# Stores of the first value and key blocks issued by ScalarE, with four staging tiles, in a hybrid decoder layer

**Trace summary.** One profiled execution on the slowest core, in us unless ns is written; L12 is line 12 of the kernel. 1 busy time (PEld: TensorE's weight loads), 2 busy tenths in 40 slices (PEclk: granted clock), 3 DMA queues, 4 the chain that ended last, 5 costly groups with the idle time before them and its releaser, 6 DMA issues.

```text
span 1882.2 us, 35831 instructions; the slowest of 8 cores (1856.3 to 1882.2 us)
## 1 busy us (share of the span) xinstructions
PE 1689.3 (90%) x11208; PEld 788.8 (42%) x11208; DVE 1137.3 (60%) x1502; ACT 847.4 (45%) x1537; POOL 229.9 (12%) x477
## 2 busy tenths in 40 slices
PE   3988978878777899999999999999999999999993
PEld 1433434434454444444444444444444434444441
DVE  3864444646554557388378468558648728837735
ACT  3522214434776555255265345345435515526422
POOL 2332210000110101001001001010110100100001
PEclk9999998979887999999999999999999999999997
DMA  9688775666866465866957867776777695795551
GB/s 271 114 124 134 130 163 118 133 134 126 170 121 173 151 186 120 286 168 196 272 166 217 237 198 219 202 220 222 189 247 219 162 280 171 191 270 159 162 174 45
DMA packets 258084, 340.74 MB, mean 181 GB/s; under 512 B 111856, under 2 KB 139760, under 8 KB 256432
## 3 DMA queue, kind: packets, MB, share of 16 engines
q1 hardware_dynamic: 245712, 303.35, 56.0%
q0 software_dynamic: 11360, 33.00, 12.4%
q10 hardware_dynamic: 832, 2.10, 0.4%
HBM read 325.63 MB, written 51.77 MB: 201 GB/s over the span
## 4 chain that ended last, share of the span: by engine, by line
PE 59%; DVE 11%; issue 10%; DMA 9%; ACT 7%; SPq 3%; POOL 0%; DVEq 0%; ACTq 0%; POOLq 0%
PE ps L729 20%; PE ps L740 12%; PE ps L469 6%; PE ps L703 4%; PE ps L465 4%; DMA ring<-tape 3%; PE ps L655 3%; PE ps L558 2%; DVE cacc L1291 2%; DMA vscr<-vst 2%; PE ps L578 2%; PE ps L619 2%; ACT abuf L979 2%; DVE cacc L1294 2%; DVE gT L1311 2%
## 5 line engine op out<-in xcount | busy, mean ns | idle before, releaser
L729 PE MATMUL ps<-CC,ring 128*128 128x512 bf16 x2816 | 628.0, 380 | 20.0 <-DVE gT L1311 9.2
L729 PEld LDWEIGHTS ps<-CC,ring 128*128 128x128 bf16 x2816 | 273.8, 98 | 360.4 <-issue 36.7
L740 PE MATMUL ps<-ring,gT 128*128 128x512 bf16 x1408 | 311.6, 379 | 10.3 <-DMA ring<-tape 9.0
L989 ACT ACTIVATE cacc<-cacc 128x512 f32<-128x512 f32 x176 | 110.9, 630 | 313.0 <-DVE cacc L1294 313.0
L740 PEld LDWEIGHTS ps<-ring,gT 128*128 128x128 bf16 x1408 | 134.8, 98 | 184.6 <-issue 30.6
L1291 DVE SCALAR_TENSOR_TENSOR cacc<-abuf,cwb,cacc 128x512 f32<-128x512 f32 x176 | 131.9, 749 | 110.7 <-ACT cacc L982 110.5
L895 ACT ACTIVATE junk<-x,mvr 128x1024 bf16<-128x1024 f32 x96 | 109.5, 1141 | 196.3 <-POOL mvr L1422 196.3
L1311 DVE TENSOR_TENSOR gT<-cacc,ps 128x512 bf16<-128x512 f32 x176 | 120.5, 684 | 72.6 <-ACT cacc L989 65.0
L920 ACT ACTIVATE PT<-ps 128x1024 bf16<-128x1024 f32 (+1 forms) x124 | 122.4, 1012 | 76.8 <-PE ps L558 76.1
L979 ACT COPY abuf<-ps 128x512 f32<-128x512 f32 x176 | 101.8, 578 | 114.8 <-PE ps L729 114.8
L1237 DVE SCALAR_TENSOR_TENSOR x<-x,ps 128x1024 f32<-128x1024 f32 x32 | 37.8, 1219 | 184.9 <-PE ps L740 184.9
(11 more groups left out here) (140 smaller groups left out, 1888.0 us busy)
## 6 DMA issues: line engine op xcount, KB each, us to landing
ring<-tape SPq DMA_DIRECT2D x648, 256.0 KB, 3.9
wog<-tape SPq DMA_DIRECT2D x112, 256.0 KB, 5.8
tape<-wch POOLq DMA_DIRECT2D x84, 256.0 KB, 5.5
x<-x SPq DMA_DIRECT2D x32, 512.0 KB, 4.7
out<-x SPq DMA_DIRECT2D x32, 512.0 KB, 3.1
qkscr<-qst SPq DMA_DIRECT2D x64, 128.0 KB, 5.0
stage<-xT SPq DMA_DIRECT2D x14, 512.0 KB, 13.0
vscr<-vst SPq DMA_DIRECT2D x32, 128.0 KB, 4.4
```

The costliest lines, as they stand in the source:

```text
L729: ins = pe.matmul(ps[:, 2 * half + f % 2, :], lhsT=ring[m % NR][:, 128 * kc:128 * (kc + 1)], rhs=CC[:, kc, 512 * w:512 * (w + 1)], start=( ...
L740: ins = pe.matmul(ps[:, down_bank(tt) + hf, :], lhsT=gT[:, f, 128 * tt:128 * (tt + 1)], rhs=ring[m % NR][:, 512 * hf:512 * (hf + 1)], star ...
```

**Old kernel.**

| | before |
|---|---|
| median of 3 runs | 1900.24 us (1891.13 to 2014.8) |
| profiled execution | 1883.81 us |
| its span (slowest core) | 1882.2 us (cores 1856.3 to 1882.2) |
| TensorE matmul busy | 1689.3 us, 90% |
| VectorE busy | 1137.3 us, 60% |
| ScalarE busy | 847.4 us, 45% |
| GpSimd busy | 229.9 us, 12% |
| DMA traffic | 340.74 MB, mean 181 GB/s |
| store of a 128x512 value tile, issue to landing | 4.4 us median |

**Reference program.**

```python
h = x @ w_in                                  # q | k | v of 8 heads of 64, u | z of 8 groups of 64
q, k = rope(q, positions), rope(k, positions) # first 16 of 64 dims
attn = dilated_attention(q, k, v)             # (window, dilation) (128,1) (512,4) (2048,16), merged by denominators
gm   = gelu(u) * (W_s[g] @ LN(gelu(z)) + b)   # chunks of 128 rows, lower triangle
x = LN1(alpha * x + concat(attn, gm) @ w_o)
x = LN2(alpha * x + w_down(gelu(dwconv3(x @ w_a)) * (x @ w_b)))
x = LN3(alpha * x + sigmoid(x @ w_g + b_g) * (p @ w_p))
# x: (8, 4096, 1024) f32, D_FF 2816
```

**Patch.** ScalarE issues the stores of the values, and of the six plain query and key chunks, of blocks 0 to 3, each right behind its eviction; SyncE keeps those of the rotary chunks 3 and 7. The values have four staging tiles in place of two. In block 3 the queries and keys are projected ahead of the values. The far masks are loaded in stage one, where VectorE waits for them after its first five late evictions and not before. The blocks 5 to 7 of x are loaded one step earlier (block 7 in two halves), and GpSimd's first loads start after another cast. SyncE loads the rotary tables for block 4 after the keys of block 3. Conversions of weights by GpSimd between projections end six projections sooner.

```diff
-    vst = [... 163 * KB + KB * i) for i in range(2)]
+    vst = [... (163, 164, 8, 9)[i] * KB) for i in range(4)]
...
-            PROJ += [("v", t8, c) for c in range(4)] + [("qk", t8, c) for c in PLAIN]
+            vs, qks = [("v", t8, c) for c in range(4)], [("qk", t8, c) for c in PLAIN]
+            PROJ += qks + vs if t8 == 3 else vs + qks
...
+    def chunk_rows(t8, c):
+        rows = qkscr[c // 4, t8].rearrange("(h d) t -> d h t", d=64)
+        k = c % 4
+        return rows[0:32, 4 * k:4 * k + 4, :] if k < 2 else rows[16 * k:16 * (k + 1), :, :]
...                                                   # TensorE, block (q, k, v)
-                project(("v", t8, 0))
-                spatial(chunks[1])
-                project(("v", t8, 1))
-                project(("v", t8, 2))
-                spatial(chunks[2])
-                project(("v", t8, 3))
-                for c in PLAIN:
-                    project(("qk", t8, c))
-                    if c == 0:
-                        spatial(chunks[3])
+                units = [key for key in PROJ if key[0] in ("v", "qk") and key[1] == t8]
+                for n, key in enumerate(units):
+                    project(key)
+                    if n in (0, 2, 4):
+                        spatial(chunks[n // 2 + 1])
...                                                   # ScalarE, evictions
-                if i >= 2:
-                    act.wait_ge(s_vst[i % 2], 16 * (i // 2))
-                act.copy(out=vst[i % 2][:], in_=ps[:, bank, :]).then_inc(s_ev, 1)
+                if i >= 4:
+                    act.wait_ge(s_vst[i % 4], 16 * (i // 4))
+                act.copy(out=vst[i % 4][:], in_=ps[:, bank, :]).then_inc(s_ev, 1)
+                act.wait_ge(s_ev, m + 1)
+                act.dma_start(out=vscr[:, 128 * i:128 * (i + 1), :].rearrange("h p c -> p h c"),
+                              in_=vst[i % 4][:].rearrange("p (h c) -> p h c", h=4)).then_inc(s_vst[i % 4], 16)
...
+                act.wait_ge(s_ev, m + 1)
+                act.dma_start(out=chunk_rows(t8, c), in_=qst[c][:]).then_inc(s_qst[c // 4], 16)
...                                                   # VectorE, ahead of attention
-        dve.wait_ge(s_mfar, 16)
         for n in range(FILL):
             late(n)
+        dve.wait_ge(s_mfar, 16)
...                                                   # GpSimd
-        pool.wait_ge(s_ctv, 2)
+        cast_wait(pool, 9)
...
             if t8 == 1:
                 load_xT(4)
+                pool.wait_ge(s_wsm, 1)
+                pool.dma_start(out=mfar[:].rearrange("p d u k -> p (d u) k"), in_=mfar_d).then_inc(s_mfar, 16)
                 load_wqk(ROPE, s_wrope)
                 pool.dma_start(out=wv[:], in_=wv_d).then_inc(s_wv, 16)
             elif t8 == 2:
                 cast_wait(pool, len(PIECES) - 1)
                 load_wqk(PLAIN, s_wqk)
+                load_xT(5)
             elif t8 == 3:
-                load_xT(5)
-            if 4 <= t8 < 6:
-                load_xT(t8 + 2)
-        convert_between(PLACE[("z", 7, 3)], len(PROJ))
+                load_xT(6)
+            elif t8 in (4, 5):
+                load_xT(7, (4 * (t8 - 4),))
+        convert_between(PLACE[("z", 7, 3)], len(PROJ) - 6)
         pool.wait_ge(s_cg, 32)
-        pool.dma_start(out=mfar[:].rearrange("p d u k -> p (d u) k"), in_=mfar_d).then_inc(s_mfar, 16)
...                                                   # SyncE
         for t8 in range(4):
-            store_value(t8, 0)
-            store_value(t8, 1)
-            store_value(t8, 2)
             store_chunk(t8, 3)
-            store_value(t8, 3)
             store_chunk(t8, 7)
-            load_tables(t8 + 1)
-            for c in (0, 1, 2, 4):
-                store_chunk(t8, c)
+            if t8 < 3:
+                load_tables(t8 + 1)
             load_qk(t8, 0)
-            store_chunk(t8, 5)
-            store_chunk(t8, 6)
             load_qk(t8, 1)
+        load_tables(4)

         sp.wait_ge(s_cg, 32)
-        for i in range(2):
-            sp.wait_ge(s_vst[i], 16 * 8)
         store_value(4, 0)
         store_value(4, 1)
+        for i in range(4):
+            sp.wait_ge(s_vst[i], 16 * (4 if i > 1 else 5))
         load_values(0, 0)
```

More of the change, by code:

```diff
@@ L177, in build @@
     qst = [sb("qst%d" % c, [128, 512], BF16, ((138, 155)[c // 4] + c) * KB) for c in range(8)]
-    vst = [sb("vst%d" % i, [128, 512], BF16, 163 * KB + KB * i) for i in range(2)]
+    vst = [sb("vst%d" % i, [128, 512], BF16, (163, 164, 8, 9)[i] * KB) for i in range(4)]
     wu = [sb("wu%d" % i, [128, D], BF16, 165 * KB + 2 * KB * i) for i in range(4)]
@@ L249, in build @@
     s_pj2, s_ev2 = sem("late_projected"), sem("late_evicted")
-    s_vst = [sem("v_out%d" % i) for i in range(2)]
+    s_vst = [sem("v_out%d" % i) for i in range(4)]
     s_wsm, s_zmv, s_zrs, s_zn = (sem(n) for n in ("wsm_made", "z_meanvar", "z_rstd", "z_affine"))
@@ L911, in exp @@
                     act.wait_ge(s_ev2, len(LATE))
-                    for i in range(2):
-                        act.wait_ge(s_vst[i], 16 * 16)
+                    for i in range(4):
+                        act.wait_ge(s_vst[i], 16 * 8)
             elif PTN[q] >= NPT:
@@ L1155, in late @@
             if kind == "v":
-                dve.wait_ge(s_vst[i % 2], 16 * (i // 2))
-                dve.tensor_copy(out=vst[i % 2][:], in_=ps[:, bank, :]).then_inc(s_ev2, 1)
+                dve.wait_ge(s_vst[i % 4], 16 * (i // 4))
+                dve.tensor_copy(out=vst[i % 4][:], in_=ps[:, bank, :]).then_inc(s_ev2, 1)
             else:
@@ L1357, in pool_program, with load_xT @@
                            op=ALU.mult).then_inc(s_wsm, 1)
-        def load_xT(t8):
-            for lo in (0, 4):
+        def load_xT(t8, parts=(0, 4)):
+            for lo in parts:
                 pool.dma_start(out=xT(t8, lo, 4), in_=xT_d[128 * lo:128 * (lo + 4), 512 * t8:512 * (t8 + 1)].rearrange(
@@ L1494, in store_chunk @@
                 evicted(sp, ("qk", t8, c))
[L1495 to L1501, removed]
+            sp.dma_start(out=chunk_rows(t8, c), in_=qst[c][:]).then_inc(s_qst[c // 4], 16)
         def load_qk(t8, j):
@@ L1520, in store_value @@
             sp.dma_start(out=vscr[:, 128 * i:128 * (i + 1), :].rearrange("h p c -> p h c"),
-                         in_=vst[i % 2][:].rearrange("p (h c) -> p h c", h=4)).then_inc(s_vst[i % 2], 16)
+                         in_=vst[i % 4][:].rearrange("p (h c) -> p h c", h=4)).then_inc(s_vst[i % 4], 16)
         def store_values(t8):
@@ L1607, in sp_program @@
             store_qk(t8)
-        for i in range(2):
-            sp.wait_ge(s_vst[i], 16 * 16)
+        for i in range(4):
+            sp.wait_ge(s_vst[i], 16 * 8)
         sp.wait_ge(s_pj2, len(LATE))
```

**Effect.** Run time went down by 1.1%.

| | before | changed |
|---|---|---|
| median | 1891.13 us of 5 runs | 1867.55 us of 5 runs |
| ratio, 95% interval | | 0.9891 [0.9858, 0.9923] |
| span, mean of the 8 cores | 1869.8 us | 1850.0 us |
| first score matmul of attention, mean of 8 | 282.3 us | 271.2 us |
| from there to the last score matmul | 346.4 us | 338.7 us |

The change makes the kernel 1.1% faster; of 1891 us that is 21 us, between 15 and 27. The medians include disturbed runs that the ratio leaves out. They lose 19.8 us: 11.1 before attention starts, 7.7 inside it and 1.0 in the rest of the kernel.

A forecast was written before the change was run, and what follows sets the result against it. TensorE was taken to run nearly without pause except at value evictions in the first two value blocks and the step into attention. Gains 12 + 12 + 2 + 2 = 28 us, less 2, from about 1892 give 1866 us, range 1846 to 1888.

The forecast's parts named there:

- less 2: Taken off the 28 us sum of gains: 2 us for stores that bunch.
- About 12 us from the value blocks: First two value blocks: with four staging tiles, TensorE's waits for ScalarE's value tile should go, about 12 us.
- Half of the step is the masks, half the staging tile: Step into attention, 255:281: VectorE held 11.5 us for far masks, plus a late value's staging tile; both should go, 12 us.
- With perhaps 2 more: Step into attention: perhaps 2 us beyond its 12, as the first key and value loads come sooner.
- attention to be shifted whole: After the step: the rest of attention and the feed-forward part only shift, and nothing there takes the gain back.
- 2 us from the later small loads: Start: GpSimd's small loads begin after the tenth cast, z weights took 17.78 us in the crowd; 2 us gained.
- ScalarE's stores hide unless the queue backs up: ScalarE's 40 store issues, 0.36 us median, 1.8 at worst, 6 to 7 us per stretch of 30, cost nothing unless queued.
- the slow side of the prediction: Every store holds ScalarE 1.8 us, 40 projections wait 0.6 us, value loads collide: about 1910 us; slower by over 2%: 0.03.

**Why the total came out right, and several steps under it did not.**

The predicted 1866 us and the measured 1867.55 us agree, and the way was forecast. The sum had 12 us from the value blocks, 12 + 2 from the step into attention, 2 from the start, less 2. Measured against the kernel before it is 21 us (ratio 0.9891 [0.9858, 0.9923]), and the parts are others: that the total came so near was in part luck.

**The main cause** of the gain is that attention no longer waits for late stores of values and keys: at the step into it TensorE waits 1.0 us for VectorE's value tile where it waited 12.2, and nothing for the keys; inside it TensorE's waits are 60.5 us where they were 65.8 (means of the cores). With four staging tiles alone the kernel took 0.9943 of the time before [0.9915, 0.9971], about 11 of the 21 us: VectorE's wait for stores of late values in 262:345 fell from 23.8 to 5.6 us, mean of the cores. The rest shows in the mean span, 1869.8 us before, 1856.2 with the tiles alone and 1849.6 with everything except ScalarE's issuing. Which of the other parts bring this rest was not tried one by one.

**"About 12 us from the value blocks": the step that failed.** The waits for a free value tile were there and went, as forecast. But TensorE's waits in those blocks are 11.0 us in the changed kernel and were 9.7 (mean of the cores; the 12.0 us for value tiles that the prediction took are those of the slowest core, and their mean is 9.4). The next wait stood right behind: GpSimd computes the rstd of z (one over its standard deviation) in line with weight conversions that wait for their landing, and VectorE stood 10.3 us for that rstd where it had stood 1.5. With four tiles alone and nothing else changed TensorE's waits were still 7.7 us, all of the new kind. With the conversions moved out of these blocks they were 2.1 us and attention started 13.6 us sooner than in the changed kernel, although it then took 4.2 us longer. The trace of before showed GpSimd waiting 28.6 us in 112:210 for those conversions to land (mean of the cores), and the prediction did not ask what would be waited for next.

**"Half of the step is the masks, half the staging tile": the sum held, the halves did not.** In the step 12.2 us of waits became 1.0. But with the masks alone moved, nothing measurable was gained (0.9983 [0.9946, 1.002]), since VectorE then waited longer for stores of values, 26.7 us in 262:345 where it had waited 23.8. With tiles and masks the ratio was 0.995: the next wait, 9.9 us for the load of block 3's keys, had come up. It was gone only in the kernels that also project and store the keys ahead of the values, with the rotary tables behind them; these two were not tried by themselves. The waits were in parallel, so the parts don't add.

**"With perhaps 2 more": mis-sized.** The prediction took attention to be shifted whole. It became 7.7 us shorter, 5.8 of that with the four tiles alone: late values are projected inside attention too, with the same tiles, and 5.1 of the 5.8 us are waits of TensorE. Before attention more was gained than the waits tell: they fell by 7.5 us, from 53.5 to 46.0, and the first score came 11.1 us sooner. The other 3.6 us go with the granted clock, 0.946 up to the first score before and 0.962 after (means of the cores). On the slowest core of each kernel the late projection that ends the step, eight matmuls, took 3.57 us at a granted clock of 0.50 and takes 1.89 us at 1.00.

**"2 us from the later small loads": the wrong sign.** The z weights came sooner, 13.85 us where they took 17.78, but the bias of z, asked for at 29.68 us, came 13.31 us later. TensorE's waits in 0:100 for z weights, a piece of x and the normalised z are 9.8 us in the kernel before, and 10.9, 10.9 and 11.6 in the three that add only masks or tiles to it; in the changed kernel they are 12.1, and in its three variants 11.9 to 12.3 (means of the cores). That is some 1.4 us worse on the average of each four; the later loads were not tried by themselves.

**"ScalarE's stores hide unless the queue backs up": it did back up, in one block.** In block 0 two of ScalarE's issues took 6.78 and 6.47 us on the slowest core, far over the 1.8 us that the prediction held for the worst, and TensorE waited 3.8 us for key tiles, mean of the cores. Nothing like the slow side of the prediction came of it; its figure of about 1910 us does not follow from its own term either, as 0.6 us on 40 projections are 24 us, which on 1892 make 1916 with nothing gained. ScalarE's timeline there:

```profile
129.33 0.59 ACT L870 CAST qst<-ps 128x512 bf16<-128x512 f32 x1 [1.31 <-PE ps L476]
130.00 6.78 ACTq L875 DMA_DIRECT2D qkscr<-qst  x1
136.87 0.58 ACT L870 CAST qst<-ps 128x512 bf16<-128x512 f32 x1 [6.95 <-PE ps L476]
...
141.25 6.47 ACTq L875 DMA_DIRECT2D qkscr<-qst  x1
```

With the loads of x back in their old places the wait was gone, though the longest issue was still 1.3 to 5.5 us by core. With SyncE issuing the stores the median was 1866.82 us against 1867.55 with ScalarE, and the ratio 0.993 against 0.9891. The Trainium skill, "DMA: Bandwidth & Descriptors", section "Issuing engines are not separate DMA queues", says that transfers run on the same 16 DMA engines whoever starts them, and that another issuer only saves issue time. The spans agree with it, 1849.6 us on the mean with SyncE and 1850.0 with ScalarE; the ratios leave room for up to 7 us.

So the total was right because the 12 us that did not come in the value blocks were made up for in part by a shorter attention and a higher clock, which were not in the sum: 26 us were forecast, and 21 came by the ratio. As an estimate from these means of the cores, the step gave 11.3 us, attention 7.7, the clock before it 3.6 and the rest of the kernel 1.0, while the start cost 2.3 and the value blocks 1.3; that adds up to 20, and the mean span fell by 19.8.

What stays open: how much ScalarE's issuing is worth (the same by span, up to 7 us by the two ratios), what the keys ahead of the values and the later small loads do by themselves, and what exactly held ScalarE's issues, since TensorE's wait behind them went with either the x loads or the conversions moved away.

**What to carry to other kernels.**

A wait in a profile can be the last of several that run side by side, as all three in the step were. Before a gain is booked, ask for each engine in the chain what it would wait for next, and book only what that leaves. An engine that does small arithmetic on the critical path should not wait in line for the landing of background transfers: 0.8 us of rstd came late behind conversions, and TensorE paid 7 us. Staging tiles pay wherever they are used again, so look for all users of a tile, not just for the block where the wait was found.

**What the runs showed of the hardware.**

- Issuing a 128 KB store of keys from ScalarE took 0.53 to 0.72 us in the median and at most 2.0 to 7.8 us, by core, while x loads, conversions and stores were in flight together. ScalarE was held that long: on core 5 it stood without work for 6.95 us around an issue of 6.78.
- A conversion of 256 KB from GpSimd's queue, 6.6 us in the median in 95:260 on core 5, took up to 22.8 to 35.6 us (by core) when the loads of two blocks of x stood ahead of it, and up to 13.2 to 17.1 us with one of them moved later.
- The granted clock stayed low after the waits on most cores. Before the change TensorE had 13.9 of 26 us of matmuls in 255:281 and a granted clock of 0.84 in 281:300, while busy 16.4 of 19 us; after it 22.9 of 26 us and 0.98 (means of the cores). By core the clock in 281:300 was 0.69 to 1.00 before, 1.00 on two of the eight, and 0.91 to 1.00 after.
